# Rotated query and key heads turned by DMA transposes from SyncE in place of TensorE's, and x's later pieces issued one a tile

## The chip, the cores and the metric

The kernel runs on eight cores of one Trainium2 chip, all with the same program: a core holds half of one prompt (2,048 positions, with 384 ahead of them that the halves share) and 16 of the 128 decode sequences. Nothing is exchanged between cores. The metric is the device time of the slowest core, in microseconds.

## The reference

Two trunk layers. Each one has an attention part with two groups of heads beside each other, one output projection, and a gated convolutional feed-forward part:

```python
h = _rmsnorm(x, p['g_attn']) * (1 + sc_a) + sh_a
q, k, v, zu, zv = jnp.split(h @ p['w_in'], IN_SPLITS, axis=-1)
q = _rope(_rmsnorm(q.reshape(b, t, N_HEADS, HEAD_DIM), p['g_q']), pos)
k = _rope(_rmsnorm(k.reshape(b, t, N_KV_HEADS, HEAD_DIM), p['g_k']), pos)
...
a_out = attend(q, k, v, p['sinks'])
u = jax.nn.gelu(zu)
vg = _layernorm(jax.nn.gelu(zv).reshape(b, t, GMLP_GROUPS, GMLP_GW), p['ln_g'], p['ln_b'])
s_out = _spatial_gate(u, vg, p['w_s'], p['b_s'])
x = x + g_a * (jnp.concatenate([a_out, s_out], axis=-1) @ p['w_out'])
h = _rmsnorm(x, p['g_ffn']) * (1 + sc_f) + sh_f
hu = h @ p['w_ffn_in']
...
x = x + g_f * ((jax.nn.silu(gate) * up) @ p['w_ffn_out'])
```

There are 8 query heads and 2 key heads of 64 numbers, a window of 128 positions with a sink per head, a model width of 1024, and a feed-forward width of 2816. What the change touches is the way from the rotated q and k to the scores: the scores contract over the 64 numbers of a head, so these have to lie along the partitions.

## The kernel before

x stays in SBUF, transposed, as `XT` (128 x 8 x 2560, f32): 20 blocks of 128 positions, block 19 being the decode sequences. Layer 0 works on blocks 0 to 19, layer 1 on 1 to 19. The first block of a layer is `kv_only`: only its keys and values are wanted. Two blocks make a tile (ten tiles a layer; layer 1's last tile has one block). An attention stage over the tiles is followed by a feed-forward stage of three passes; the change lies in the attention stage.

The order of work is written out by hand: `layer_flow(l)` gives a list of steps (kind, object, argument), and each engine runs down the same list, taking up the kinds in which it has a part. So the position of a step in the list is its place in each engine's queue. For block i, the loop appends, shortened: `sc` 0 (scores against the previous block's keys), out-projections `wo` of the tile before, `sc` 1, for the first block of a tile `sq` (squares of the tile two ahead), `ada` (a pair of modulation products, in layer 0 two pairs of columns a block while they last), `qkv` of block i + 2, `tqk` of block i + 1, `pv`, `ss`/`on`/`qn`/`rope` of block i + 2 and block i, in the first block of a tile `nrm`, `zv` and `u` of the next tiles, then `to` and `z`.

The heads' way. TensorE projects q, k and v with positions on the partitions (`qkv`, line 488). ScalarE squares them (L927), VectorE sums and scales (L1090, L1095), and GpSimd multiplies by the gain, rotates (L1324 to L1328) and casts into one buffer `qkb` of 128 x 640 bf16 (L1332, signal `POOL_ROPE` "cast"). Then comes the step `tqk`: TensorE turns the five 128 x 128 pieces of `qkb` (four of query heads, one of key heads; only the last for a `kv_only` block) into a bank of PSUM (L600), and ScalarE copies the bank to `qkT[B.col % 4]` (L944, signal `ACT_QKT`). The scores (L624; L619 for the decode block against the cache) read `qkT`. The next block's cast waits until TensorE has read `qkb`.

```python
for c in range(4 if B.kv_only else 0, 5):
    ins = e.transpose(bank[:, c * 128:c * 128 + 128], qkb[:, c * 128:c * 128 + 128], idb[:])
ins.then_inc(*PE_TQK.up(B.n))
```

Two PSUM banks form a ring (`ps_ring`, the function `bank_of`): the steps `nrm`, `zv`, `u`, `tqk`, `wo` and `bias` take them in turn, and each waits in `ring_free` until the reader of the step two before it is done.

SyncE issues x in ten pieces of 1 MB (`load_x(i)`, L1389): 0 and 1 at the start, 2 after the weights of u are in, 3 to 9 one behind the other after the weights of q, k and v are in. Behind them it issues the identity `idf`, and then follows the steps: the stores of k and v (L1424, L1426) for blocks 18 and 19, and the store of gvs (L1429) at the step `xh` of block 19, which waits for the last of GpSimd's two extra products of that block (L1346, L1347). GpSimd issues the weight loads; the pairs of `w_ada` (L1259) go out at `ada`, two buffers in turn, each when TensorE has used the one before. The pair of a first block stands behind that block's layer norm (L1342, L1344) on GpSimd.

## Time and profile before

| | |
|---|---|
| median of 3 runs | 1747.12 us (1746.32 to 1749.58) |
| the profiled execution | 1746.86 us, of which the slowest core's span is 1745.0 us |
| spans of the cores | 1733.2 to 1745.0 us |
| TensorE busy in the span | 1584.3 us (91%) |
| VectorE, ScalarE, GpSimd busy | 1122.5, 985.2, 704.6 us |
| attention stage of layer 0, of layer 1 | about 96 to 400 us, about 932 to 1235 us |

The profile shows one execution on its slowest core, core 0. Times on a row count from the start of its span. TensorE's and its weight loads' rows stand as PE and PEld, VectorE as DVE, ScalarE as ACT, GpSimd as POOL, SyncE's queue as SPq. `sb_OV` is one large buffer of SBUF in which nearly all working tensors lie, so rows are told apart by their line.

### The profile page before, as it was taken

To read this page: it belongs to the slowest core of one execution; us is meant where nothing else is said; L and a number is where in the kernel's file an instruction comes from. 1 tells how busy PE (TensorE), PEld (TensorE's weight loads), DVE (VectorE), ACT (ScalarE), POOL (GpSimd) and SP (SyncE) were. 2 spreads that over 40 slices of the span, in tenths; PEclk is the share of its full clock that TensorE was granted. 3 is DMA by queue.
4 is the path that set the end of the run, shared out by engine and by line. 5 is a ranking of instruction groups with operands and counts; after the bars stand their busy time and mean duration, and the time that the engine had idled before them with its cause. 6 is when DMAs were issued, how large, how long until landed. Compare 5 with 4: busy or idle time off the path is not lost.

```text
span 1745.0 us, 32767 instructions; the slowest of 8 cores (1733.2 to 1745.0 us)
## 1 busy us (share of the span) xinstructions
PE 1584.3 (91%) x11572; PEld 1000.0 (57%) x11572; DVE 1122.5 (64%) x2227; ACT 985.2 (56%) x1792; POOL 704.6 (40%) x953
## 2 busy tenths in 40 slices
PE   1379899989999999999998899998999999999998
PEld 1146666655555555555554566665566666656665
DVE  0146666759973798469823666674898389738972
ACT  1357676656662567257714667665667256626750
POOL 2055666634440354024412566664344034404530
PEclk9679999989999999999999999998899999999999
DMA  9993442236754476538495022223476487638736
GB/s 166 193 245 68 73 74 50 30 70 101 136 102 79 81 127 102 90 58 138 77 180 102 14 37 38 38 25 74 88 137 110 83 161 130 112 67 164 128 71 131
DMA packets 61293, 172.23 MB, mean 99 GB/s; under 512 B 12992, under 2 KB 25792, under 8 KB 60112
## 3 DMA queue, kind: packets, MB, share of 16 engines
q0 software_dynamic: 43136, 142.86, 48.6%
q1 hardware_dynamic: 18000, 27.29, 5.4%
q8 instruction: 98, 1.61, 0.4%
q14 instruction: 59, 0.48, 0.1%
HBM read 301.47 MB, written 11.49 MB: 179 GB/s over the span
## 4 chain that ended last, share of the span: by engine, by line
PE 77%; DMA 8%; ACT 5%; DVE 4%; issue 4%; POOL 2%; ACTq 0%; DVEq 0%; POOLq 0%; SPq 0%
PE ps_ring L488 20%; PE ps_qkv L488 19%; PE ps_pv L747 17%; PE ps_scores L488 13%; PE ps_ring L689 5%; DMA sb_OV<-w_in_u 2%; DMA sb_XT<-xT 2%; DMA sb_OV<-w_ada 2%; DMA sb_OV<-w_ffn_out 1%; ACT sb_OV L851 1%; DVE sb_OV L1158 1%; PE ps_pv L488 1%; ACT sb_OV L918 1%; DVE sb_OV L1006 1%; PE ps_pv L641 1%
## 5 line engine op out<-in xcount | busy, mean ns | idle before, releaser
L1361 POOL TENSOR_TENSOR sb_OV<-sb_OV 128x368 bf16<-128x368 f32 (+2 forms) x264 | 260.7, 989 | 519.2 <-ACT sb_OV L881 436.0
L488 PE MATMUL ps_qkv<-sb_OV 128*128 128x370 bf16 (+4 forms) x2048 | 372.1, 337 | 16.4 <-DVE sb_OV L1095 13.9
L488 PE MATMUL ps_ring<-sb_OV 128*128 128x370 bf16 (+5 forms) x2312 | 371.8, 316 | 9.6 <-ACT sb_OV L807 5.3
L747 PE MATMUL ps_pv<-sb_OV 128*128 128x368 bf16 (+2 forms) x2112 | 346.8, 326 | 11.0 <-DVE sb_XT L1204 7.3
L488 PEld LDWEIGHTS ps_ring<-sb_OV 128*128 128x128 bf16 x2312 | 221.2, 98 | 145.7 <-issue 19.6
L488 PEld LDWEIGHTS ps_qkv<-sb_OV 128*128 128x128 bf16 x2048 | 203.6, 101 | 162.0 <-issue 40.3
L747 PEld LDWEIGHTS ps_pv<-sb_OV 128*128 128x128 bf16 x2112 | 207.6, 98 | 147.5 <-issue 17.6
L488 PE MATMUL ps_scores<-sb_OV 128*128 128x370 bf16 (+2 forms) x1408 | 241.5, 324 | 0.0
L488 PEld LDWEIGHTS ps_scores<-sb_OV 128*128 128x128 bf16 x1408 | 137.3, 98 | 89.6
L876 ACT ACTIVATE sb_OV<-ps_qkv,sb_small 128x368 f32<-128x368 f32 (+2 forms) x180 | 119.7, 666 | 104.6 <-PE ps_qkv L488 104.6
L876 ACT ACTIVATE sb_OV<-ps_ring,sb_small 128x368 f32<-128x368 f32 (+2 forms) x172 | 114.3, 667 | 105.9 <-PE ps_ring L488 105.9
L1204 DVE SCALAR_TENSOR_TENSOR sb_XT<-ps_pv,sb_MOD,sb_XT 128x368 f32<-128x368 f32 (+2 forms) x80 | 48.6, 611 | 188.0 <-PE ps_pv L747 188.0
L689 PE MATMUL ps_ring<-sb_OV 128*128 128x256 bf16 (+1 forms) x1280 | 150.0, 274 | 18.6 <-ACT sb_OV L953 13.2
L876 ACT ACTIVATE sb_OV<-ps_scores,sb_small 128x368 f32<-128x368 f32 (+2 forms) x176 | 116.6, 666 | 59.0 <-PE ps_scores L488 56.3
L689 PEld LDWEIGHTS ps_ring<-sb_OV 128*128 128x128 bf16 x1280 | 117.1, 101 | 46.2 <-issue 32.9
L881 ACT ACTIVATE sb_OV<-sb_OV 128x368 f32<-128x368 f32 (+2 forms) x264 | 133.9, 509 | 0.1
L1324 POOL TENSOR_TENSOR sb_OV<-sb_OV 128x640 f32<-128x640 f32 (+1 forms) x39 | 63.5, 1629 | 158.5 <-DVE sb_OV L1095 158.5
L1177 DVE SCALAR_TENSOR_TENSOR sb_OV<-ps_qkv,sb_small,sb_OV 128x368 f32<-128x368 f32 (+2 forms) x180 | 109.8, 610 | 10.4 <-ACT sb_OV L876 7.3
L1179 DVE SCALAR_TENSOR_TENSOR sb_OV<-ps_qkv,sb_small,sb_OV 128x368 f32<-128x368 f32 (+2 forms) x180 | 110.2, 612 | 6.4
L1177 DVE SCALAR_TENSOR_TENSOR sb_OV<-ps_scores,sb_small,sb_OV 128x368 f32<-128x368 f32 (+2 forms) x176 | 107.3, 610 | 9.5 <-ACT sb_OV L876 6.2
L1177 DVE SCALAR_TENSOR_TENSOR sb_OV<-ps_ring,sb_small,sb_OV 128x368 f32<-128x368 f32 (+2 forms) x172 | 104.9, 610 | 12.3 <-ACT sb_OV L876 9.2
L1342 POOL TENSOR_SCALAR sb_OV<-sb_OV 128x128 f32<-128x128 f32 x148 | 82.8, 568 | 73.9 <-DVE sb_OV L1068 73.9
(138 smaller groups left out, 1872.7 us busy)
## 6 DMA issues: line engine op xcount, KB each, us to landing
sb_OV<-w_ffn_in POOLq DMA_DIRECT2D x132, 512.0 KB, 6.2
sb_OV<-w_ffn_out POOLq DMA_DIRECT2D x48, 704.0 KB, 8.2
sb_OV<-w_ada POOLq DMA_DIRECT2D x48, 512.0 KB, 7.2
sb_XT<-xT SPq DMA_DIRECT2D x10, 1024.0 KB, 23.0
yT<-sb_XT SPq DMA_DIRECT2D x2, 2944.0 KB, 13.4
sb_OV<-w_out POOLq DMA_DIRECT2D x2, 2048.0 KB, 33.4
sb_OV<-w_in_q POOLq DMA_DIRECT2D x4, 768.0 KB, 35.3
sb_OV<-tables SPq DMA_DIRECT2D x2, 1152.0 KB, 26.1
```

Of the source, the lines that this page charges most:

```text
L488: ins = e.matmul(out, a, b, start=i == 0, stop=i == len(pairs) - 1)
L641: ins = e.matmul(PV[:, kv, h * 65:h * 65 + 65], P[:, kb, kv, h * 128:h * 128 + 128], vr[(B.col - 1 + kb) % NV][:, kv, 0:65], start=kb == 0 ...
L689: ins = e.matmul(bank_of(kind, X, arg)[:, c * N:c * N + N], WOUT[:, k, f0:f0 + 128], mixT[T.par][:, k, T.lo:T.W], start=k == 0, stop=k == 7)
L747: ins = e.matmul(PS[4 + u % 2][:, 0:B.OW], WD[n % NWD][:, f, :], actT[:, f, o:o + B.OW], start=f == 0, stop=f == NF - 1)
L876: e.activation(conv[half][A.turn(v) % NCV][:, 0:B.OW], ps[:, 2:B.N], AF.Identity, bias=conv_bT[:, l, j:j + 1], scale=conv_wT[:, l, 2, j:j ...
L881: e.activation(cg, cg, AF.Silu)._wait_ge(*DVE_CONV.at((A.n, w, 0, 0))).then_inc(*ACT_SILU.up((A.n, w)))
L1177: e.scalar_tensor_tensor(dst, ps[:, 1:B.N - 1], conv_wT[:, A.l, 1, j:j + 1], dst, ALU.mult, ALU.add)._wait_ge(*ACT_CONV.at((A.n, v, half)) ...
L1179: e.scalar_tensor_tensor(dst, ps[:, 0:B.N - 2], conv_wT[:, A.l, 0, j:j + 1], dst, ALU.mult, ALU.add)._wait_ge(*DVE_CONV.at((A.n, v, half, ...
L1204: e.scalar_tensor_tensor(xs, yb[:, 0:B.W], MOD[l][:, 40 + m, 0:1], xs, ALU.mult, ALU.add)._wait_ge(*PE_DOWN.at((A.n, u))).then_inc(*DVE_FX ...
L1324: e.tensor_tensor(qkn[:, c0:640], qkn[:, c0:640], gqk[:, c0:640], ALU.mult)._wait_ge(*DVE_QN.at(B.n)).then_inc(*POOL_ROPE.up((B.n, "g")))
L1342: ins = e.tensor_scalar(zg, zg, lnr[:, B.b, j:j + 1], lnb[:, B.b, j:j + 1], ALU.mult, ALU.add)
L1361: e.tensor_tensor(actT[:, f, o:o + B.OW], conv[0][i][:, 0:B.OW], conv[1][i][:, 0:B.OW], ALU.mult)._wait_ge(*ACT_SILU.at((A.n, v))).then_in ...
```

## The change

The step `tqk` leaves TensorE and ScalarE and becomes SyncE's: at its place in SyncE's run through the steps, SyncE waits for the cast of the block and issues five DMA transposes (one for a `kv_only` block) from `qkb` to `qkT`, with the signal `QKT_IN`, named `heads_turned`. The scores wait for `QKT_IN` of their block, and the next block's cast waits for it too. The ring of two banks loses the step. Where TensorE's transposes waited for the identity `idb`, its first transposes of mixed heads (`to`) do so now. SyncE issues only piece 3 of x ahead of the steps, and piece idx + 1 at the step `sq` of tile idx, for idx 3 to 8.

```diff
-        ring = [s for _, _, opening, steps in plans for s in opening + steps if s[0] in ("nrm", "zv", "u", "tqk", "wo", "bias")]
+        ring = [s for _, _, opening, steps in plans for s in opening + steps if s[0] in ("nrm", "zv", "u", "wo", "bias")]
...
@@ TensorE @@
-                    elif kind == "tqk":
-                        B = X
-                        if l == 0 and B is blks[0]:
-                            e.wait_ge(*IDB_IN.at(0))
-                        ring_free(kind, X, arg)
-                        bank = bank_of(kind, X, arg).bitcast(BF16)
-                        e.wait_ge(*POOL_ROPE.at((B.n, "cast")))
-                        for c in range(4 if B.kv_only else 0, 5):
-                            ins = e.transpose(bank[:, c * 128:c * 128 + 128], qkb[:, c * 128:c * 128 + 128], idb[:])
-                        ins.then_inc(*PE_TQK.up(B.n))
                     elif kind == "sc":
...
-                        e.wait_ge(*ACT_QKT.at(B.n))
+                        if kb == 0 and B.fi == 0:
+                            e.wait_ge(*QKT_IN.at(B.n - 1))
+                        e.wait_ge(*QKT_IN.at(B.n))
...
                     elif kind == "to":
                         B = X
+                        if l == 0 and B.fi == 0:
+                            e.wait_ge(*IDB_IN.at(0))
@@ ScalarE @@
-                    elif kind == "tqk":
-                        B, i, c0 = X, blks.index(X), 4 if X.kv_only else 0
-
-                        if i >= 4:
-                            e.wait_ge(*PE_SC.at((B.n - 3, 1)))
-                        e.activation(qkT[B.col % NQK][:, c0:5, :], heads(bank_of(kind, X, arg).bitcast(BF16)[:, c0 * 128:640], 5 - c0, 128), AF.Copy)._wait_ge(
-                            *PE_TQK.at(B.n)).then_inc(*ACT_QKT.up(B.n))
@@ GpSimd, the cast at L1332 @@
                         if i > 0:
-                            e.wait_ge(*PE_TQK.at(blks[i - 1].n))
+                            e.wait_ge(*QKT_IN.at(blks[i - 1].n))
@@ SyncE @@
-                    for i in range(3, 10):
-                        load_x(i)
+                    load_x(3)
                     e.dma_start(out=idf[:], in_=I["ident"][:, :]).then_inc(*IDF_IN.up(0, 16))
...
                 for kind, X, arg in steps:
-                    if kind == "rope" and X.out:
+                    if kind == "sq" and l == 0 and 3 <= X.idx < 9:
+                        load_x(X.idx + 1)
+                    elif kind == "rope" and X.out:
...
+                    elif kind == "tqk":
+                        i, c0 = blks.index(X), 4 if X.kv_only else 0
+                        if i >= 4:
+                            e.wait_ge(*PE_SC.at((X.n - 3, 1)))
+                        e.wait_ge(*POOL_ROPE.at((X.n, "cast")))
+                        for c in range(c0, 5):
+                            e.dma_start(out=qkT[X.col % NQK][:, c, :], in_=qkb[:, c * 128:c * 128 + 128], transpose=True).then_inc(*QKT_IN.up(X.n if c == 4 else (X.n, c), 16))
```

Lines of the changed kernel have other numbers: 488 is 489 there, 641 is 632, 689 is 682, and the transposes are issued on line 1420.

SyncE's queue before, in layer 0, from the last load ahead of x's later pieces to the stores of blocks 18 and 19:

```order
L1401 DMA sb_OV<-bs 8x1024
L1389 DMA sb_XT<-xT 128x8x256 x8
L1416 DMA sb_idf<-ident 128x128
L1424 DMA vp<-sb_OV 128x128
L1426 DMA kp<-sb_OV 128x128
L1424 DMA vs<-sb_OV 128x128
L1426 DMA ks<-sb_OV 128x128
```

Here x's pieces 2 to 9 (x8) stand together at the front. After, from the same load on, up to pieces 4, 5 and 6:

```order
L1387 DMA sb_OV<-bs 8x1024
L1375 DMA sb_XT<-xT 128x8x256 x2
L1401 DMA sb_idf<-ident 128x128
L1420 DMA_TRANSPOSE sb_OV<-sb_OV 128x128 x11
L1375 DMA sb_XT<-xT 128x8x256
L1420 DMA_TRANSPOSE sb_OV<-sb_OV 128x128 x10
L1375 DMA sb_XT<-xT 128x8x256
L1420 DMA_TRANSPOSE sb_OV<-sb_OV 128x128 x10
L1375 DMA sb_XT<-xT 128x8x256
```

Pieces 2 and 3 of x stay together; each later one stands behind the transposes of the first block of a tile, and behind each piece come the ten transposes of the next two blocks.

At the end of layer 0 the stores and transposes of blocks 18 and 19 in SyncE's queue stand like this after the change (the x25 are those of blocks 13 to 17, gvs is the store of block 19's v rows):

```order
L1420 DMA_TRANSPOSE sb_OV<-sb_OV 128x128 x25
L1411 DMA vp<-sb_OV 128x128
L1413 DMA kp<-sb_OV 128x128
L1420 DMA_TRANSPOSE sb_OV<-sb_OV 128x128 x5
L1411 DMA vs<-sb_OV 128x128
L1413 DMA ks<-sb_OV 128x128
L1423 DMA gvs<-sb_OV 128x512
L1420 DMA_TRANSPOSE sb_OV<-sb_OV 128x128 x5
```

The five transposes of block 19 stand last, behind the store of gvs.

TensorE's queue in the second block of a tile before, from the q/k/v projection over the transposes (L600), pv (L641) and an out-projection (L689) to the work on the mixed heads:

```order
L488 MATMUL ps_qkv<-sb_OV 128x512 x8
L488 MATMUL ps_qkv<-sb_OV 128x256 x8
L600 MATMUL ps_ring<-sb_idb,sb_OV 128x128 x5
L641 MATMUL ps_pv<-sb_OV 128x65 x16
L689 MATMUL ps_ring<-sb_OV 128x256 x16
L665 MATMUL ps_pv<-sb_idb,sb_OV 128x128 x4
L673 MATMUL ps_pv<-sb_OV 128x512
L675 MATMUL ps_pv<-sb_OV 128x128 x4
```

The transposes stand between the projection and pv. After:

```order
L489 MATMUL ps_qkv<-sb_OV 128x512 x8
L489 MATMUL ps_qkv<-sb_OV 128x256 x8
L632 MATMUL ps_pv<-sb_OV 128x65 x16
L682 MATMUL ps_ring<-sb_OV 128x256 x16
L658 MATMUL ps_pv<-sb_idb,sb_OV 128x128 x4
L666 MATMUL ps_pv<-sb_OV 128x512
L668 MATMUL ps_pv<-sb_OV 128x128 x4
```

Only the row with the five transposes is gone; pv stands right behind the projection. In ScalarE's queue the copy L944 leaves in the same way, between the copy of v (L933) and the scaling of x (L807).

## Rows read from the trace of the kernel before

**Rows 1.** The page, part 4: chain that ended last, shares of the span by engine.
```profile
PE 77%; DMA 8%; ACT 5%; DVE 4%; issue 4%; POOL 2%; ACTq 0%; DVEq 0%; POOLq 0%; SPq 0%
```

**Rows 2.** Windows, one tile of layer 1: stretch, length, busy us, clock, DMA share, GB/s.
```profile
1103.17:1131.01 27.84, 26.41 (x252) 18.50 (x253) 18.23 (x46) 20.17 (x35) 17.13 (x23) 1.00 0.20 36
```

**Rows 3.** The chain in that tile: start us, us, what.
```profile
1101.53 0.28 PE ps_ring L600 x5
...
1117.13 0.28 PE ps_ring L600 x5
...
1119.68 0.69 DVE sb_OV L1006
```

**Rows 4.** Time line of TensorE: start us, us, group, idle before it and its releaser.
```profile
1120.98 0.39 PE L624 MATMUL ps_scores<-sb_OV 64*128 64x512 bf16 x2
1122.28 1.91 PE L689 MATMUL ps_ring<-sb_OV 128*128 128x256 bf16 x16 [0.90 <-ACT sb_OV L953]
...
1138.92 0.39 PE L624 MATMUL ps_scores<-sb_OV 64*128 64x512 bf16 x2
...
1189.94 0.39 PE L624 MATMUL ps_scores<-sb_OV 64*128 64x512 bf16 x2
```

**Rows 5.** Groups by line: count, busy us, mean ns, idle before them.
```profile
L600 PE MATMUL ps_ring<-sb_idb,sb_OV 128*128 128x128 bf16 x187 | 17.3, 223 | 2.0 <-POOL sb_OV L1332 2.0
...
L944 ACT ACTIVATE sb_OV<-ps_ring 128x640 bf16<-128x640 bf16 x37 | 26.2, 709 | 0.6 <-PE ps_ring L600 0.6
```

**Rows 6.** Time line of TensorE at the start of layer 0's tiles.
```profile
96.07 4.22 PE L488 MATMUL ps_ring<-sb_OV 128*128 128x512 bf16 x11 [0.40 <-ACT sb_OV L944]
```

**Rows 7.** Time line of GpSimd: the casts of rotated heads.
```profile
168.75 0.72 POOL L1332 CAST sb_OV<-sb_OV 128x640 bf16<-128x640 f32 x1
...
1109.57 0.72 POOL L1332 CAST sb_OV<-sb_OV 128x640 bf16<-128x640 f32 x1
...
1126.89 0.72 POOL L1332 CAST sb_OV<-sb_OV 128x640 bf16<-128x640 f32 x1
...
1137.40 0.72 POOL L1332 CAST sb_OV<-sb_OV 128x640 bf16<-128x640 f32 x1
...
1181.64 0.72 POOL L1332 CAST sb_OV<-sb_OV 128x640 bf16<-128x640 f32 x1
```

**Rows 8.** SyncE's first issue, and DMA issues: count, KB each, us to landing.
```profile
1.06 0.39 SPq L1394 DMA_DIRECT2D sb_OV<-cT  x1
...
vp<-sb_OV SPq DMA_DIRECT2D x2, 64.0 KB, 1.6
...
vs<-sb_OV SPq DMA_DIRECT2D x2, 64.0 KB, 4.5
```

**Rows 9.** Start of layer 0: SyncE's piece 3, its landing, block 1's cast and scores.
```profile
60.02 23.39 SPq L1389 DMA_DIRECT2D sb_XT<-xT  x1
...
sb_XT<-xT SPq DMA_DIRECT2D x1, 1024.0 KB, 35.3
...
90.36 0.72 POOL L1332 CAST sb_OV<-sb_OV 128x640 bf16<-128x640 f32 x1
...
104.79 0.39 PE L624 MATMUL ps_scores<-sb_OV 64*128 64x512 bf16 x2
```

**Rows 10.** The chain in layer 0: pairs of w_ada loads, start us, us.
```profile
112.79 12.66 DMA sb_OV<-w_ada
...
178.92 8.68 DMA sb_OV<-w_ada
```

**Rows 11.** Last blocks: SyncE's store of gvs and ScalarE's second exponential, layers 0, 1.
```profile
368.21 0.33 SPq L1429 DMA_DIRECT2D gvs<-sb_OV  x1
...
374.09 1.01 ACT L918 ACTIVATE sb_OV<-ps_scores 128x1024 bf16<-128x1024 f32 x1
...
1200.12 0.33 SPq L1429 DMA_DIRECT2D gvs<-sb_OV  x1
...
1208.50 1.00 ACT L918 ACTIVATE sb_OV<-ps_scores 128x1024 bf16<-128x1024 f32 x1
```

More of the change, by code:

```diff
@@ L421, in build_nc @@
         WOUT_IN, TAB_IN, WST_IN, BRW_IN, BST_IN = (sig(n) for n in ("w_out_in", "tables_in", "wst_in", "brow_in", "bstage_in"))
+        QKT_IN = sig("heads_turned")
         KTC_IN, VC_IN, CC_IN = sig("cache_k_in"), sig("cache_v_in"), sig("cache_conv_in")
@@ L429, in build_nc @@
         PE_MOD, DVE_MOD = sig("pe_mod"), sig("dve_mod")
-        PE_BIAS, PE_NRM, PE_ZV, PE_U, PE_QKV, PE_TQK, PE_SC, PE_PV, PE_OT, PE_TO, PE_Z, PE_WO = (
-            sig("pe_" + n) for n in ("bias", "nrm", "zv", "u", "qkv", "t_qk", "scores", "pv", "t_sample", "t_o", "z", "wout"))
-        ACT_SQ, ACT_RSTD, ACT_H, ACT_GZ, ACT_U, ACT_LN, ACT_P, ACT_SQK, ACT_V, ACT_RS, ACT_QKT, ACT_OS, ACT_MIX = (
-            sig("act_" + n) for n in ("sq", "rstd", "h_a", "gz", "u", "ln", "p", "sqk", "v", "rs", "qk_t", "sample_o", "mix"))
+        PE_BIAS, PE_NRM, PE_ZV, PE_U, PE_QKV, PE_SC, PE_PV, PE_OT, PE_TO, PE_Z, PE_WO = (
+            sig("pe_" + n) for n in ("bias", "nrm", "zv", "u", "qkv", "scores", "pv", "t_sample", "t_o", "z", "wout"))
+        ACT_SQ, ACT_RSTD, ACT_H, ACT_GZ, ACT_U, ACT_LN, ACT_P, ACT_SQK, ACT_V, ACT_RS, ACT_OS, ACT_MIX = (
+            sig("act_" + n) for n in ("sq", "rstd", "h_a", "gz", "u", "ln", "p", "sqk", "v", "rs", "sample_o", "mix"))
         DVE_WST, DVE_BIAS, DVE_XR, DVE_HS, DVE_LN, DVE_LNB, DVE_MASK, DVE_ON, DVE_SS, DVE_QN, DVE_VF, DVE_GATE, DVE_X = (
@@ L513, in ring_free @@
                     e.wait_ge(*ACT_U.at((X2.n, a2)))
-                elif k2 == "tqk":
-                    e.wait_ge(*ACT_QKT.at(X2.n))
                 elif k2 == "bias":
```

## Prediction

> **What bounds the kernel now.** Read first the chain that ended last [rows 1]: TensorE holds 77% of it, so a change counts by what it does to TensorE's queue. Then a tile of the attention stage [rows 2]: 27.84 us, TensorE busy 26.41 us at a granted clock of 1.00 (2.4 GHz), ScalarE 20.17, GpSimd 17.13, the DMA engines at 0.20 of their time. What is taken from another engine pays only where TensorE waits for it.
>
> The pieces of the chain in such a tile [rows 3] show where it waits. In the first block of a tile (transposes at 1101.53) it runs through, from the q/k/v projection over pv into the zv and u products. In the second (1117.13) it leaves TensorE: after the projection it goes to VectorE (1119.68) and over ScalarE back at 1122.28, where the time line shows 0.90 us of idle, ended by ScalarE's copy of mixed heads [rows 4]. That detour starts when the projection ends, at 1117.13, and no transpose lies on it: ScalarE reads the projection's banks, VectorE sums squares, normalises o and scales x.
>
> **What goes.** 187 transposes of 223 ns [rows 5] overlap, five taking 0.28 us of the chain [rows 3]. In a first block this is gained: TensorE does the next thing at once, and the engines fed by it move with it. In a second block pv, an out-projection and the scores come 0.28 us sooner, but the detour does not, so the idle of 0.90 becomes 1.18: nothing. There are nine such first blocks a layer (those with zv and u products behind them): 18 x 0.28 = 5.0 us gained.
>
> ScalarE's 37 copies of 709 ns [rows 5] go too, worth nothing in the steady state: in the second block the copy stood before a scaling that waits for VectorE anyway. Only at the start of a layer does TensorE wait for that copy, 0.40 us [rows 6], since the bank that zv wants was the transposes'; the second layer starts likewise: 0.8 us gained. Without the transposes in the ring, each user waits for an older user of its bank, never a later one; no new wait there.
>
> **What comes: a batch of five transfers.** Call L the time from the end of GpSimd's cast to the landing of the fifth transpose. Two engines wait on L, TensorE twice a tile and GpSimd once [rows 7, 4]:
> - The first block's cast ends at 1109.57 + 0.72 = 1110.29; its scores start at 1120.98: 10.7 us of cover.
> - The second's ends at 1127.61; its scores are due at 1138.92: 11.3 us.
> - The next cast overwrites the buffer that the batch reads. It is due at 1137.40: 9.8 us. GpSimd holds that cast, and behind it the layer norm and weight loads, until the batch has landed.
>
> With L over 9.8 that cast starts at 1127.61 + L, its batch lands at 1127.61 + L + 0.72 + L, and is due a tile after 1120.98, at 1148.82. So two batches fit a tile up to L = 10.25; above it each tile grows by 2 x (L - 10.25).
>
> No row shows a DMA transpose. From below: SyncE's issue of a 128-row transfer takes 0.39 us and a 64 KB store alone lands in 1.6 [rows 8]: 5 x 0.39 + 1.6 = 3.6 us. From above: five that don't overlap, each at the 4.5 us that such a store took beside weight loads: 22.5 us. I take five without overlap at the unloaded 1.6 and one issue, L = 5 x 1.6 + 0.39 = 8.4: each moves half the bytes of that store, but is cut more finely.
>
> Of this the Trainium skill says, in "VectorE: DVE Perf Modes", § The three transpose paths, that a 128x128 bf16 transpose through the DMA crossbar takes 1309 ns against 390 on TensorE; five would be an estimated 6.5 us, and the sum would be that of the cheap case below. Its § Rules for kernel authors would leave this transpose to TensorE where PSUM will do; the price of that here is the 0.28 us a batch above.
>
> In steady tiles L = 8.4 is covered. At the end of layer 1, where the last tile is one block, a cast ends at 1182.36 and its scores start at 1189.94 [rows 7, 4]: 7.6 us. Lost: 0.8 us.
>
> **The last block of each layer.** SyncE goes through the steps in order, and ahead of block 19's transposes stands the store of gvs, which waits for GpSimd's last two products. Before, it is issued at 368.21 and at 1200.12 [rows 11], some us after the cast, which those products follow on GpSimd. The batch goes out behind it, at 368.54, and lands at 376.9. Then come the scores of the cache (0.4), their exponential (1.0), the scores of the block (0.4) and the second exponential, at 378.8 in place of 374.09 [rows 11]; pv waits for that, and the next stage for pv. Lost: 4.7 us. In layer 1: 1200.45 + 8.4 + 1.8 = 1210.7 in place of 1208.50, lost: 2.2. Both grow one to one with L.
>
> **The start of layer 0.** SyncE's x piece 3 is issued at 60.02, holds the queue for 23.4 us and lands 35.3 us later, at 95.3 [rows 9]. Block 0's single transpose is issued behind it and lands at some 95.3 + 1.6, about 97. Block 1's cast, at 90.36 before, waits for that and ends near 97.7; its batch lands at 106.1, where the scores were to start at 104.79 [rows 9]. That is 1.3 us late; ScalarE has a table to load before it can use them, so I put down 0.8 lost.
>
> **x one piece a tile.** Before, seven pieces were queued from 60 us on, and beside them the pair of w_ada loads issued at 112.79 took 12.66 us against 8.68 for a later one [rows 10], 4.0 us more, on the chain. Now only piece 4 can be under way there, and I take half back: 2.0 us gained. Against it: pieces 5 to 9 go out each behind a first block's batch. The cast ends at 169.47 [rows 7], the pair of w_ada loads follows at 178.92 and is on the chain for 8.68 us [rows 10]. A piece has the bytes of one load of the pair, so at least 4.3 us; issued at 169.47 plus SyncE's time for five transposes (2 to 7 us) it is partly still landing when the pair starts. That costs between 0 and 4.0 us each; I take 0.6 on five: 3.0 lost. x itself is never late: the square that wants a piece comes a whole tile after the step that issues it.
>
> **Sum.** - 5.0 - 0.8 + 0.8 + 4.7 + 2.2 + 0.8 - 2.0 + 3.0 = + 3.7 us. On the profiled execution's own 1746.86 us that is 1750.6. That run is 0.3 us under the median of 1747.12, on which it is 1750.8. I say 1751.
>
> **Rivals.**
> - The batch is cheap (not slower). At L = 5.5 no batch is late but layer 0's last (5.5 - 3.7 = 1.8 lost), and the pieces of x are out of the weight loads' way: - 5.0 - 0.8 - 2.0 + 1.8 = - 6.0, 1741. It decides below L = 6.5. For it speaks the lower bound, and DMA engines four fifths idle [rows 2].
> - The batch is too long. It decides at L = 10.25, that is at 2.05 us a transpose: TensorE stands before scores in every tile, 2 us a tile for each us of L, with some 16 steady tiles 32 us. L = 11 gives 24 us, and 4 x 2.6 = 10 at the starts and ends: 1785; the upper bound over 400 us more. Against it: 1.9 us of cover over my L. For it: the second block's batch runs while GpSimd's weight loads are in flight, which is how a 64 KB store came to 4.5 us and x's piece to 35.3. The Trainium skill, "DMA: Bandwidth & Descriptors", § Rules for kernel authors, would have many small transfers gathered into one, as under 64 KB it is mostly overhead; each of these has 32 KB. By that rule this rival is the time.
> - The pieces of x cost more beside the w_ada pairs: the full 4.0 on all five is 17 us more than I put down, 1768; half of it 1758. It decides where a piece is issued later than about 5 us after the cast. For it: the pair at 178.92 ends on the chain, without slack. Against it: SyncE's issue is short in [rows 8].
> - The change doesn't do what it says: the first blocks' 0.28 us turn up in a wait as the second blocks' do. Then 1756. The chain speaks against it [rows 3].
>
> **How the numbers follow.** Forecast (L from 6.5 to 10.25): 43%, its own range 1744 to 1757. Cheap batch: 25%, 1738 to 1744. Batch too long: 24%, 1758 and up. x beside the weights: 5%, 1755 to 1768. No effect: 3%. Below 0.2% (3.5 us) a measurement of this kernel can't tell a change from none. Faster by more than that, under 1743.6, is nearly all of the cheap case: 0.23. Within it, up to 1750.6: the rest of that and a little under half of the forecast, 0.22. Slower: 0.55. The range reaches from 1739, L near 5, to 1785, L = 11.
>
> **What would show it.** L itself: the issue and landing of the transposes, and whether TensorE's scores wait for a DMA. If L is under 9.8, no wait before scores in steady tiles; pv stands right behind the projection, the idle before the first out-projection of a tile is 1.2 us in place of 0.90, and a tile such as the one in [rows 2] takes 27.6 us. In each layer's last tile TensorE's scores wait for a transpose issued right behind gvs. GpSimd's cast of block 1 starts near 97 us in place of 90.4. The w_ada pair after 112 us lands within 10.7 us. I am wrong if a transpose takes over 2 us, or if the weight loads make it do so in layer 0 alone: then the waits stand before scores there, and not in layer 1's last tiles, which load no w_ada.

## The result and the profile after

The changed kernel takes 1781.53 us (1779.08 to 1782.94) beside 1746.72 us before (1746.01 to 1749.58): ratio 1.0195, 95% interval 1.0177 to 1.0212, 34.8 us slower by the medians. The forecast was 1751, range 1739 to 1785. The profiled execution spans 1779.0 us on core 0, before 1745.0.

The chain of work that ended last, page of the kernel after, by engine and by line:

```profile
PE 71%; DMA 11%; SPq 5%; POOL 4%; issue 3%; DVE 3%; ACT 3%; another core or an unknown queue 0%; DVEq 0%; ACTq 0%; POOLq 0%
PE ps_qkv L489 18%; PE ps_ring L489 17%; PE ps_pv L740 16%; PE ps_scores L489 13%; DMA sb_OV<-sb_OV 5%; PE ps_ring L682 4%; DMA sb_OV<-w_ada 3%; SPq L1420 3%; DMA sb_XT<-xT 2%; SPq L1375 2%; POOL sb_OV L1328 1%; DMA sb_OV<-w_ffn_out 1%; DVE
```

Against [rows 1], TensorE falls from 77% to 71%, and SyncE's queue, with 0% before, has 5%: the transposes, as transfers (`sb_OV<-sb_OV`) and as issues (L1420), are on the path with 8%. The instructions of L1420 with their durations, who waited for them (us, times) and their time from issue to landing:

```profile
L1420 SPq DMA_TRANSPOSE sb_OV<-sb_OV x187: 1094/1232/2772, 93.1 to 1235.1; - x187
...
  PE ps_scores L615: 27.8, 9
  POOL sb_OV L1318: 19.3, 8
  PE ps_scores L610: 13.7, 2
...
DMA to landing us min/median/max: 2.2/2.7/12.6
```

By the medians a transpose holds SyncE's queue for 1.23 us and has landed 2.7 us after its issue began; but one landed only after 12.6. TensorE waited 27.8 + 13.7 = 41.5 us before scores, in eleven places only. So it is not a cost of every tile. Where it lies, stage by stage, by the starts of the norm's products (operand `sb_ones`) in TensorE's time line, on each kernel's slowest core, in us (worked out as differences of starts; the last column is the difference of the medians over all eight cores of the same two executions):

| stage | before | after | difference | median of cores |
|---|---|---|---|---|
| layer 0, up to the norm of the fourth tile | 131.7 | 137.8 | +6.1 | +6.5 |
| its six steady tiles | 178.0 | 190.5 | +12.5 | +7.4 |
| its end, up to the third 392-column group of the FFN | 91.4 | 101.7 | +10.3 | +11.2 |
| the FFN, and layer 1 up to its second norm | 521.6 | 521.2 | -0.4 | -1.3 |
| layer 1's first tiles, up to the fourth norm | 65.1 | 66.5 | +1.4 | +3.4 |
| its six steady tiles | 169.6 | 165.6 | -4.0 | -3.9 |
| its end, up to the norm on `ps_pv` | 67.2 | 80.5 | +13.3 | +9.9 |
| the rest | 520.5 | 515.3 | -5.2 | -3.0 |

Rounded, the differences of the slowest cores make the 34.0 us. One core's stage is uncertain by some us: layer 0's six tiles take 174.8 to 182.0 us on the eight cores before, and 182.0 to 190.5 after. The last line isn't shown to be an effect of the edit: the granted clock there was 0.98 before and 1.00 after, the eight cores of the kernel before take 515.4 to 522.2 us, and in the kernels below the slowest core takes between 515.2 and 520.5. Up to the third norm of layer 0, ahead of the first scores, the kernel after is 3.0 us later already (97.6 against 94.6; the runs below lie from 93.7 to 95.5). The kernel `gvs_last` below has the same batches up to there and reaches that norm at 94.6, so these 3 us aren't theirs.

**A steady tile of layer 1.** Windows of the kernel after (columns as in [rows 2]), and the same tile in TensorE's time line, from the zv product over the second block's projection and first out-projection to the next zv product:

```profile
1102.72:1130.02 27.30, 25.61 (x243) 17.88 (x242) 18.69 (x48) 18.97 (x33) 17.64 (x25) 1.00 0.30 53
```

```profile
1102.52 7.11 PE L489 MATMUL ps_ring<-sb_OV 128*128 128x512 bf16 x48
...
1113.64 2.76 PE L489 MATMUL ps_qkv<-sb_OV 128*128 128x512 bf16 x16
...
1120.35 0.39 PE L615 MATMUL ps_scores<-sb_OV 64*128 64x512 bf16 x2
1121.55 1.91 PE L682 MATMUL ps_ring<-sb_OV 128*128 128x256 bf16 x16 [0.81 <-ACT sb_OV L939]
```

The kernel before, from the same projection to the next zv product, with ScalarE's copy of the turned heads beside it:

```profile
1114.37 2.76 PE L488 MATMUL ps_qkv<-sb_OV 128*128 128x512 bf16 x16
...
1129.96 1.04 PE L488 MATMUL ps_ring<-sb_OV,sb_ones 128*128 128x256 bf16 x8
...
1130.16 0.71 ACT L944 ACTIVATE sb_OV<-ps_ring 128x640 bf16<-128x640 bf16 x1
...
1131.01 7.11 PE L488 MATMUL ps_ring<-sb_OV 128*128 128x512 bf16 x48
```

27.30 us against 27.84 [rows 2], and no wait for a DMA before the scores. From the second block's projection to the out-projection it is 1121.55 - 1113.64 = 7.91 us; before, 1122.28 [rows 4] - 1114.37 = 7.91 too. So the second block's transposes were worth nothing, as worked out. The gain of 0.54 has three parts. From the out-projection to the norm's products it is 0.28 (7.68 before, 7.40 after): the first block's transposes. From the norm's products to the zv product it is 0.17 (1129.96 to 1131.01, after 1128.95 to 1129.83): before, the zv product waited for ScalarE's copy, which ends at 1130.87, since it takes the bank that the transposes had. In all six tiles it starts 0.14 or 0.15 us behind the end of that copy; in `mid_l1` below this stretch is 1.05 us in the last tile with a copy and 0.87 in the first one without. The last 0.08, from the zv product to the second block's projection, has no cause shown. The DMA share rose from 0.20 to 0.30.

Six tiles at 0.54 would be 3.2 us, not 4.0. The rest is the clock. On each of the eight cores of the kernel before, two of the six tiles take 29.2 to 29.4 us and the others at most 27.9; after, only one takes over 28.8. Windows over one such tile before and over the same tile after (columns as in [rows 2]):

```profile
1072.77:1102.13 29.36, 27.95 (x259) 19.00 (x256) 18.95 (x47) 20.17 (x36) 18.92 (x26) 0.94 0.21 37
...
1074.35:1101.65 27.30, 25.62 (x248) 17.90 (x245) 18.19 (x45) 18.97 (x34) 17.55 (x25) 1.00 0.29 52
```

The granted clock is 0.94 against 1.00, and the difference 2.06 us, some 1.6 more than in a usual tile. Why the second slow tile is gone no run isolates. One of the other tiles gains nothing (27.86 and 27.85); the kernel after waits 0.76 us for a batch in it.

**Layer 0's steady tiles** grew by 2 us each. The chain there, after:

```profile
154.83 11.09 DMA sb_OV<-w_ada
...
187.09 10.00 DMA sb_OV<-w_ada
...
219.80 10.60 DMA sb_OV<-w_ada
```

Issues of SyncE and GpSimd ahead of the first of them:

```profile
152.92 0.59 SPq L1375 DMA_DIRECT2D sb_XT<-xT  x1
...
154.22 1.15 POOL L1245 DMA_DIRECT2D sb_OV<-w_ada  x2
```

x's piece goes out 1.3 us ahead of the pair, since the batch of the first block, 7 us of SyncE's queue, stands before it, and the pair takes 10 to 11 us against 8.68 [rows 10], in every tile. TensorE's granted clock over the six tiles fell from 0.98 to 0.94, so the products behind a wait can cost more too: the 16 of the out-projection at 158.04 take 3.57 us after, where those at 152.14 before take 1.91.

**The ends of the layers.** SyncE, GpSimd and TensorE at the end of layer 0 after: the last batch but one, the w_ffn_in loads beside it, the scores that wait for it, then the last batch behind gvs:

```profile
364.04 6.80 SPq L1420 DMA_TRANSPOSE sb_OV<-sb_OV  x5
364.72 2.73 POOL L1252 DMA_DIRECT2D sb_OV<-w_ffn_in  x5 [0.76 <-PE ps_ring L489]
...
382.34 0.61 PE L615 MATMUL ps_scores<-sb_OV 64*128 64x512 bf16 x2 [7.72 <-DMA sb_OV<-sb_OV]
...
389.66 0.33 SPq L1423 DMA_DIRECT2D gvs<-sb_OV  x1
390.14 6.20 SPq L1420 DMA_TRANSPOSE sb_OV<-sb_OV  x5
...
397.72 0.61 PE L610 MATMUL ps_scores<-sb_OV 64*128 64x32 bf16 x32 [5.09 <-DMA sb_OV<-sb_OV]
```

The five of 364.04 need 18.3 us until the scores can start at 382.34; the five of 390.14, with no load beside them, 7.6. That is a second suspect besides the order behind gvs, and the experiments part them. In layer 1 the last batch but one is long too (issued at 1190.69, scores at 1204.99), beside two 512 KB loads of the cache (L1303 and L1304, issued at 1192.51 and 1194.29).

### The profile page after: what moved, and what is told of

It is laid out like the page before. It is cut to its first block, busy times and chain, and to the rows that moved or that the text cites. A ratio compares the mean times of both kernels' runs of the same rounds, so it can differ in the third digit from the quotient of the medians.

```text
span 1779.0 us, 32504 instructions; the slowest of 8 cores (1760.9 to 1779.0 us)
## 1 busy us (share of the span) xinstructions
PE 1576.3 (89%) x11385; PEld 992.6 (56%) x11385; DVE 1118.9 (63%) x2227; ACT 962.8 (54%) x1753; POOL 701.8 (39%) x953
## 3 DMA queue, kind: packets, MB, share of 16 engines
q1 hardware_dynamic: 47920, 33.44, 7.3%
## 4 chain that ended last, share of the span: by engine, by line
PE 71%; DMA 11%; SPq 5%; POOL 4%; issue 3%; DVE 3%; ACT 3%; another core or an unknown queue 0%; DVEq 0%; ACTq 0%; POOLq 0%
PE ps_qkv L489 18%; PE ps_ring L489 17%; PE ps_pv L740 16%; PE ps_scores L489 13%; DMA sb_OV<-sb_OV 5%; PE ps_ring L682 4%; DMA sb_OV<-w_ada 3%; SPq L1420 3%; DMA sb_XT<-xT 2%; SPq L1375 2%; POOL sb_OV L1328 1%; DMA sb_OV<-w_ffn_out 1%; DVE sb_OV L1144 1%; ACT sb_OV L844 1%; PE ps_pv L489 1%
## 5 line engine op out<-in xcount | busy, mean ns | idle before, releaser
L489 PEld LDWEIGHTS ps_ring<-sb_OV 128*128 128x128 bf16 x2312 | 221.6, 98 | 145.0 <-issue 22.2
L682 PE MATMUL ps_ring<-sb_OV 128*128 128x256 bf16 (+1 forms) x1280 | 158.3, 283 | 16.7 <-ACT sb_OV L939 11.0
L682 PEld LDWEIGHTS ps_ring<-sb_OV 128*128 128x128 bf16 x1280 | 121.8, 105 | 48.4 <-issue 31.2
L911 ACT ACTIVATE sb_OV<-ps_scores 128x1024 bf16<-128x1024 f32 x74 | 75.2, 1017 | 68.6 <-PE ps_scores L615 62.6
```

The costliest lines, as they stand in the source:

```text
L489: ins = e.matmul(out, a, b, start=i == 0, stop=i == len(pairs) - 1)
L682: ins = e.matmul(bank_of(kind, X, arg)[:, c * N:c * N + N], WOUT[:, k, f0:f0 + 128], mixT[T.par][:, k, T.lo:T.W], start=k == 0, stop=k == 7)
L911: e.activation(P[:, arg, :, :], S[:, :, :], AF.Exp, scale=0.125)._wait_ge(*PE_SC.at((B.n, arg))).then_inc(*ACT_P.up((B.n, arg)))
```

## The experiments

Eleven kernels in twelve runs and three groups, each group beside runs of the kernel before on the same chip (1743.6, 1744.9 and 1745.9 us). Ratios are to those. The stage lengths are taken as above.

### What do x's pieces cost alone?

All heads stay with TensorE; only x's later pieces go out one a tile. In the first kernel behind the layer norm of a tile, which is where the pair of w_ada loads starts; in the second right behind the cast. `x_at_pair`:

```diff
-                    for i in range(3, 10):
-                        load_x(i)
+                    load_x(3)
...
+                    if kind == "sq" and l == 0 and 3 <= X.idx < 9:
+                        e.wait_ge(*POOL_LNA.at(tiles[X.idx - 2].full[0].n))
+                        load_x(X.idx + 1)
```

> The kernel before, TensorE's transposes and all, with one thing of the change: x's pieces 4 to 9 are issued one a tile, each when the layer norm of the tile's first block is done, which is 1.3 us ahead of the pair of w_ada loads on GpSimd. In the changed kernel's trace a piece goes out at that moment (152.92, the pair at 154.22), and five tiles of layer 0 (from the norm at 137.9 to that at 301.1) take 14.5 us more than before. If x beside the pair is the cause, this kernel shows the same w_ada pieces of some 10 to 11 us on its chain in place of 8.3 and is 10 to 16 us slower than the kernel before, 1757 to 1763. If the transposes themselves slow the weight loads, it is within 3 us of before, 1744 to 1750.

`x_at_cast`, with the wait

```diff
+                        e.wait_ge(*POOL_ROPE.at((tiles[X.idx - 2].blks[0].n, "cast")))
```

> As the run above, but a piece of x is issued at once when GpSimd's cast of that block is done, some 8.8 us ahead of the pair of w_ada loads. If the cost is the overlap with the pair and nothing else of x, the piece (about 6 us) has landed by then: 1743 to 1749, with w_ada pieces of 8 to 9 us on the chain and the early relief of the pair at 112.8 us. If any later x costs, it is as slow as the run above.

Measured: 1.0105 (1.0012 to 1.0199) and 0.9976 (0.995 to 1.0002). Repeated in more rounds the second is faster than before:

> The kernel with x's pieces behind the cast and every head turned by TensorE, once more in more rounds: 0.9976 if its gain is real, 1.000 if not.

Measured: 0.9970 (0.9958 to 0.9982). The chains of layer 0, first x at the pair, then x at the cast:

```profile
111.43 12.57 DMA sb_OV<-w_ada
...
146.76 12.82 DMA sb_OV<-w_ada
...
182.73 13.04 DMA sb_OV<-w_ada
```

```profile
144.72 9.54 DMA sb_OV<-w_ada
...
175.88 9.49 DMA sb_OV<-w_ada
...
207.15 9.53 DMA sb_OV<-w_ada
```

The same bytes, issued 8.4 us ahead of the pair (135.70 and 144.11) in place of 1.2 us (144.93 and 146.16), make the pair 3.3 us shorter; at the cast the piece had landed by 142.82, before the pair went out. Over the later tiles the gap is smaller (10.37, 9.19 and 9.72 us at the pair, 9.53, 8.93 and 8.51 at the cast). At the pair the six tiles take 195.9 us (before: 178.0), at the cast 181.7 and 178.2 in the two runs; as medians of the eight cores 191.3, 178.9 and 175.5 against 177.6. At the cast the pair of 12.66 us at the start [rows 10] has also left the chain: the fourth norm starts at 127.5 and 127.9 instead of 131.7. At the pair it has not, 12.57 us at 111.43, with piece 4 of x issued at 109.28 beside it. So x's new place explains the long tiles of layer 0 without one DMA transpose. Where on the way the 0.3% of the second kernel arise is less sure: on the slowest cores 5.2 us of the difference stand in the rest, which varies by itself; by the medians of the cores layer 0's tiles end 3.3 and 5.8 us sooner than before.

### What do transposes cost where x is out of the way?

Only layer 1 turned by DMA (`l1_only`), with x, gvs and layer 0 as before:

```diff
+        def turned(B):
...
+            return B.l == 1
```

> Layer 0 as in the kernel before (TensorE's transposes, all of x up front), only layer 1's batches on SyncE. In the changed kernel's trace layer 1's attention stage takes 307.9 us against 297.2. If that is layer 1's own (start under the load of w_out, the last two blocks), this is some 10.7 us slower than before: 1757. If it is a consequence of what layer 0 left behind, 1747 or under. Its steady tiles should take 27.3 us.

Measured: 1.0065 (1.0038 to 1.0093), 11 us; its six steady tiles take 165.5 us, its end 79.1. Then without the starts and ends, in layer 1 and in both layers:

```diff
-            return B.l == 1
+            return B.l == 1 and 4 <= i <= 16
```

> Only blocks 4 to 16 of layer 1 are turned by DMA; x, the gvs store, layer 0 and both ends of layer 1 are as before. Theory (a batch is hidden in the steady tiles and the loss of the changed kernel comes from the starts, the ends and x): each of the six and a half steady tiles of layer 1 takes 27.3 us in place of 27.84, as in the trace of the changed kernel, so 3.5 us less, ratio 0.998. Rival 1 (only first blocks' 0.28 us counts, as predicted): 1.8 us less, 0.999. Rival 2 (a batch costs something wherever it stands): the tiles take 27.9 or more and the ratio is 1.000 or above.

```diff
-            return B.l == 1
+            return 4 <= i <= 16
```

> The same in both layers, blocks 4 to 16 of layer 0 too, with x's pieces queued up front as before. Theory (in layer 0 the tiles of the changed kernel grew by some 2.5 us each because x's pieces ran beside the w_ada loads, not because of the transposes): tiles of layer 0 as before, 28.8 us or a little less, no w_ada wait over 9 us, ratio 0.996 to 0.998. Rival (batches issued beside w_ada loads are late in layer 0, or hold the w_ada loads up): the tiles of layer 0 take 30 us or more and the ratio is 1.004 or above.

Measured: 0.9985 (0.9975 to 0.9995) and 0.9992 (0.9983 to 1.0002). Layer 1's six tiles take 165.5 and 165.6 us against 169.6; in every kernel of this study with a single batch there they take 165.3 to 165.8, in every one without 169.5 or 169.6. Layer 0's six tiles take 174.9 us in `mid_both` against 178.0: TensorE waits for a batch there up to 1.99 us in a tile, but on the whole the batches beside the w_ada loads cost nothing. The loss is all at the starts, at the ends and in x. Of the 4.0 us that layer 1's tiles gain, a part goes again at its end, which takes 71.2 us in `mid_l1` against 67.2 (medians of the cores 71.1 and 68.5). That `mid_both` isn't better than `mid_l1` has no cause shown; the intervals overlap.

The counter-test puts x's pieces one a tile into `mid_both`, where SyncE issues them behind a batch:

> The same with blocks 4 to 16 of layer 0 turned too; there x's piece now goes out behind the batch of the first block, as in the changed kernel. Theory (x beside the w_ada pair costs, the transposes don't): tiles 4 to 8 of layer 0 are again 31 to 34 us long with w_ada waits of 10 us, 8 to 12 us lost, ratio 1.003 to 1.006. Rival (x's pieces were only harmful together with a late start): 0.996.

Measured: 1.0050 (1.0031 to 1.0069), six tiles of 193.4 us. Issues of SyncE and GpSimd, then the chain:

```profile
141.84 0.56 SPq L1402 DMA_DIRECT2D sb_XT<-xT  x1
...
142.91 1.15 POOL L1272 DMA_DIRECT2D sb_OV<-w_ada  x2
```

```profile
143.53 12.72 DMA sb_OV<-w_ada
...
178.96 10.54 DMA sb_OV<-w_ada
```

### The ends: the order behind gvs, or the loads beside the batch?

`gvs_last` issues the last batch of each layer ahead of the store of gvs:

```diff
-                    elif kind == "xh" and X.samp:
-                        e.wait_ge(*POOL_GVS.at((l, "b")))
-                        e.dma_start(out=O["gvs"][l * 128:(l + 1) * 128, :], in_=gz[X.fi % 2]).then_inc(*OUT_GV.up(l, 16))
+                        if X.samp:
+                            e.wait_ge(*POOL_GVS.at((l, "b")))
+                            e.dma_start(out=O["gvs"][l * 128:(l + 1) * 128, :], in_=gz[X.fi % 2]).then_inc(*OUT_GV.up(l, 16))
```

> The changed kernel with block 19's five transposes ahead of the store of gvs in SyncE's queue, in both layers. Its cast is done at about 383.0 and 1220.4 in the changed kernel's trace, the first transpose issued at 390.1 and 1230.1. The prediction's sum had 4.7 + 2.2 = 6.9 us for this: then 1781.5 - 6.9 = 1774.6. If the last tile is by now wholly bound by this batch, the whole 7.1 + 9.7 = 16.8 us come back: 1764.7. If ScalarE's and VectorE's feed-forward work takes over as the last wait, as it was in the kernel before, it lies between, nearer the first.

Measured: 1.0195 (1.0114 to 1.0275), an interval too wide to tell 7 us from none; so the stages must tell. Layer 1's end takes 80.6 us (after: 80.5), layer 0's 100.1 (after: 101.7). SyncE, GpSimd and TensorE at layer 1's end:

```profile
1217.38 2.73 POOL L1279 DMA_DIRECT2D sb_OV<-w_ffn_in  x5
1217.52 7.14 SPq L1447 DMA_TRANSPOSE sb_OV<-sb_OV  x5
...
1236.35 0.61 PE L628 MATMUL ps_scores<-sb_OV 64*128 64x32 bf16 x32 [8.72 <-DMA sb_OV<-sb_OV]
```

The batch now goes out right behind its cast, but beside the w_ffn_in loads, and the scores start 18.8 us after its issue, with a wait of 8.72 us where the kernel after waits 8.59 behind gvs. What was won in order was lost in landing. In layer 0 the last batch goes out at 382.40 and has landed at 389.61, and its scores no longer wait for it; but the batch before it, beside the loads, now holds the scores up for 10.28 us in place of 7.72. `clear_end` in addition moves those loads behind the two gvs products:

```diff
-                    elif kind == "u" and X is tiles[-1] and arg == 1:
-                        e.wait_ge(*PE_QKV.at(tiles[-2].blks[-1].n))
-                        e.wait_ge(*PE_U.at((X.n, 1)))
-                        for f in range(NWG):
-                            load_up(l, 0, f)
...
+                            e.wait_ge(*PE_QKV.at(tiles[-2].blks[-1].n))
+                            e.wait_ge(*PE_U.at((tiles[-1].n, 1)))
+                            for f in range(NWG):
+                                load_up(l, 0, f)
```

> The changed kernel with the last batch of each layer ahead of the gvs store, and with GpSimd's six first w_ffn_in loads moved behind its two gvs products, so that the last two batches of a layer run without them. Theory (a batch is long where 512 KB weight loads are in flight): block 19's batch lands within 9 us of its cast, where it took 19 us in the kernel with the gvs store moved alone, the end of each layer is 6 to 10 us shorter than there, and the ratio is 1.008 to 1.013 in place of 1.0195. Rival (the batches at the end are long for another reason): landings of 8 to 14 us as before, ratio 1.018 or above.

Measured: 1.0104 (1.0086 to 1.0122), as the theory had it. The interval touches that of `gvs_last`, but the stages part the two: over the eight cores layer 1's end takes 70.7 to 71.9 us against 74.0 to 80.8, layer 0's 91.5 to 94.5 against 99.1 to 102.0. The same place:

```profile
1208.30 6.20 SPq L1446 DMA_TRANSPOSE sb_OV<-sb_OV  x5
...
1216.58 2.74 POOL L1279 DMA_DIRECT2D sb_OV<-w_ffn_in  x5
...
1218.24 0.57 PE L628 MATMUL ps_scores<-sb_OV 64*128 64x32 bf16 x32
```

No wait for a DMA is left before these scores. Layer 1's end takes 71.0 us, within the 67.2 to 71.2 of the kernels whose end is TensorE's; layer 0's end takes 92.1 against 100.1 in `gvs_last`, though a wait of 5.1 us for its last batch is left. So the same five transposes land late beside 512 KB weight loads and not without them: that is shown by moving the loads alone. The loads take about as long either way: from the first issue to the last landing 17.3 us in layer 0 after, 18.1 in `clear_end`.

### How much room is there for a batch?

`l1_twice` is `gvs_last` with each batch of layer 1's middle issued twice:

```diff
+                        if l == 1 and 4 <= i <= 16:
+                            e.wait_ge(*PE_SC.at((X.n - 2, 1)))
+                            for c in range(c0, 5):
+                                e.dma_start(out=qkT[(X.col + 1) % NQK][:, c, :], in_=qkb[:, c * 128:c * 128 + 128], transpose=True).then_inc(*QKT_IN.up((X.n, "again", c), 16))
```

> The kernel with the gvs store moved, and in layer 1 each batch of blocks 4 to 16 is issued twice, so that ten transposes follow a cast; the result is the same. Theory (two engines wait on a batch, and a tile has room for two of 10.25 us): the time from cast to last landing rises from about 8 us to 1.1 + 9 x 1.25 + 2.4 = 14.8, and each steady tile of layer 1 grows by 2 x (14.8 - 10.25) = 9 us, to 36 us, 50 to 60 us in all. Rival 1 (TensorE waits once a tile, since the batches of a tile overlap): 4.5 us a tile, 25 to 30 us in all. Rival 2 (the cover is larger than worked out, a tile stays at 27.3): no change.

Measured: one run of 1812.04 us, 33 over what the ratio of `gvs_last` makes of this group's before (1744.9 x 1.0195 = 1778.9); layer 1's six tiles take 196.3 us against 165.8. TensorE's waits for transposes in these tiles, then GpSimd's casts:

```profile
1071.03 0.61 PE L633 MATMUL ps_scores<-sb_OV 64*128 64x512 bf16 x2 [4.45 <-DMA sb_OV<-sb_OV]
...
1104.01 0.61 PE L633 MATMUL ps_scores<-sb_OV 64*128 64x512 bf16 x2 [4.35 <-DMA sb_OV<-sb_OV]
```

```profile
1054.58 0.72 POOL L1345 CAST sb_OV<-sb_OV 128x640 bf16<-128x640 f32 x1
1071.52 0.72 POOL L1345 CAST sb_OV<-sb_OV 128x640 bf16<-128x640 f32 x1
1088.33 0.72 POOL L1345 CAST sb_OV<-sb_OV 128x640 bf16<-128x640 f32 x1
```

From the cast's end, 1055.30, to the scores at 1071.03 are 15.7 us, 0.9 more than expected. A tile takes 1104.01 - 1071.03 = 33.0 us, 5.7 more than 27.3, and TensorE waits once in it. From the first block's scores to the end of the next first block's cast, 1089.05, are 18.0 us, before 1138.12 - 1120.98 = 17.1 [rows 7, 4]. So a tile is L plus 17 to 18 us, which makes it grow about one for one, not two for one, above an L of about 10. The slope is worked out from this one L; no second one was run. The second block's cast has moved: it starts 0.5 us after the first block's scores, before 5.9 us after them, since it doesn't wait for them. That gives the second batch 5.4 us more room. Rival 1 of the expectation (TensorE waits once a tile) was the right one; it had 25 to 30 us in all, and the six tiles grew by 30.5.

### Can x go first?

`x_first` is `clear_end` with x's piece right behind the cast of a first block, ahead of its batch:

```diff
-                    if kind == "sq" and l == 0 and 3 <= X.idx < 9:
-                        load_x(X.idx + 1)
...
+                        if l == 0 and 1 <= X.T.idx <= 6 and X is X.T.blks[0]:
+                            load_x(X.T.idx + 3)
```

> As the kernel with the w_ffn_in loads moved (ratio 1.0104), and x's pieces 4 to 9 are issued on SyncE right behind the cast of a tile's first block, ahead of its transposes, in place of behind them. Theory A (x's piece beside the w_ada pair is what made the tiles of layer 0 long, and a piece alone lands in 7 us): the w_ada wait falls from 10 to 9.5 us or less, the tiles of layer 0 take 31 us or less, ratio about 1.005. Theory B (a batch beside a 1 MB load is as long as beside weight loads): the landing of the last transpose of each such batch rises from 2.4 to 8 us, TensorE waits some 4 us before the scores of each first block, and the ratio is 1.015 or more.

Measured: 1.0121 (1.0094 to 1.0148), between the two theories and no better than `clear_end`; the six tiles take 185.2 us against 186.4 (medians of the cores 182.4 and 185.2). The chain in layer 0 has one w_ada row left, and TensorE's time line has a wait for a batch in its place:

```profile
248.38 8.49 DMA sb_OV<-w_ada
```

```profile
220.81 0.61 PE L633 MATMUL ps_scores<-sb_OV 64*128 64x512 bf16 x2 [7.08 <-DMA sb_OV<-sb_OV]
```

In layer 0 something is beside something else in either order: what the w_ada pair gets back, a batch loses.

### A version that beats both

`mid_l1_x` keeps what paid: layer 1's blocks 4 to 16 by DMA, and x at the cast, with no transposes in layer 0's queue.

> Candidate for the best: blocks 4 to 16 of layer 1 turned by DMA, and x's pieces one a tile behind the cast of a first block, no transposes by DMA in layer 0. If the two gains add up (0.9985 and 0.9976 measured apart): 0.996. If the second was noise: 0.9985.

Measured: 1735.53 us, 0.9954 (0.9941 to 0.9968), 8 us faster than before. The fourth norm of layer 0 starts at 125.8, and layer 1's six tiles take 165.3 us: the two gains add up.

## Why the prediction was right or wrong

That the change is slower was right, and 1781.5 lies in the range; 1751 was 30 us too low, and most of the loss lies where the working had put only small terms. That the range held it is in part luck: its upper end of 1785 was drawn for a batch that is late in every tile (L = 11), and no steady tile of layer 1 was like that.

- **A first block's 0.28, a second's nothing.** The second half is right to the hundredth (7.91 us in both kernels). A tile takes 27.30 and not 27.6, six of them 4.0 us less and not 6 x 0.28 = 1.7. The step that failed is the one that put ScalarE's copies at nothing in the steady state: the zv product waited 0.17 us a tile for the first block's copy, because it takes the transposes' bank. The working had this wait only at a layer's start. Some 1.6 us more are the second slow tile, a clock that no term had. The idle before the out-projection was to be 1.2; it is 0.81, with more of the wait ahead of o's transposes instead (0.54 on VectorE's L1072, before 0.27 on L1086).
- **L = 8.4.** In the clear it is less: in layer 0's last batch 7.6 us from the first issue to the scores. In a steady tile of layer 1, with a w_ada load issued at 1102.59, it is more, from 1099.58 to some 9.8 us later, where GpSimd's second cast stands 0.47 us for it:

```profile
1098.86 0.72 POOL L1318 CAST sb_OV<-sb_OV 128x640 bf16<-128x640 f32 x1
...
1109.50 0.72 POOL L1318 CAST sb_OV<-sb_OV 128x640 bf16<-128x640 f32 x1 [0.47 <-DMA sb_OV<-sb_OV]
```

  GpSimd's cover was 9.45 us there, not quite enough for it, and TensorE's was enough: the tile is 27.30. In the first two steady tiles of layer 1 TensorE waited, too, 1.07 and 0.76 us before scores, where the prediction had no wait. L isn't built as thought, either: SyncE holds its queue for 1.23 us a transpose and the landings overlap, where I took five landings one after another. The page of the Trainium skill named in the prediction ("VectorE: DVE Perf Modes", § The three transpose paths) has 1309 ns for one transpose by DMA; the 1.23 us of queue are near that, while the landing comes 2.2 us or more after the start of the issue.
- **Taking one L for the whole kernel was the step that failed.** But for the batch behind gvs in layer 0 (5.09 us), the long waits stood where loads were beside the batch: it took 18.3 us in layer 0's end beside w_ffn_in, 14.4 (cast end 1190.62, scores 1204.99) in layer 1's beside the cache's loads. The rival of the long batch named the cause, but put it into every tile. It also looked at the w_ada loads alone, of which layer 1's last tiles have none; the loads that told were others, and those tiles have them. For w_ffn_in the cause is shown by `clear_end`; for the cache's loads and for the starts it is argued from the landings.
- **The last blocks** (4.7 and 2.2, and 0.8 for layer 1's last tile) cost 10.3 and 13.3 us. That the last batch goes out behind gvs is what the rows show, yet it is little of the cause: ahead of gvs it is as late in layer 1, and in layer 0 its wait goes but the end is only 1.6 us shorter. The term named the queue; the runs name the w_ffn_in loads.
- **The start of layer 0** (0.8) cost 6.1 us, 3.0 of it before the first batch matters, and those not by the batches; `gvs_last` has 4.1 in all. The block 1 cast came at 98.74, close to the 97 foretold, but the batches behind it were late, 6.19 and 4.81 us at the scores of blocks 1 and 2. Layer 1's start was to gain 0.4 and lost 1.4 (3.4 by the medians of the cores).
- **The relief of 2.0** for the pair at 112.79 was too small where it shows at all: `x_at_cast` starts its tiles 4.2 us sooner. In the kernel after, the late batches took its place.
- **x beside the w_ada pairs** (3.0, at most 17 more): the six tiles lost 12.5 us in place of a sum of 1.3, and 17.9 in `x_at_pair`. The term was mis-sized. A piece was said to have the bytes of one load of the pair; it has those of both, 1024 KB against two of 512, and out of the pair's way it took 7.1 us to land (135.70 to 142.82 in `x_at_cast`), not 4.3. Its condition, a piece later than 5 us after the cast, was met: 152.92 against a cast that ends at 145.91, 7.0 us. Besides, the working had SyncE's time as 2 to 7 us and then priced the piece as if it were near the lower end.
- **Two for one above L = 10.25**: the threshold holds (about 10), the slope is one for one by the one L that was run.

## What to carry to other kernels

A transfer that takes over work in the stream of a busy engine has two prices, the hold on its queue and its landing, and the second has to be read at each place where other loads are in flight, not once for a quiet one. Here the landing decided. Loads beside a batch did no harm where the next use was some 10 us off and one or two of them ran, as in the steady tiles; where five stood beside it at a layer's end, they did. So keep such batches to stretches whose cover exceeds the landing beside the loads that run there, or move the loads. A transfer that is only moved in a queue should be costed by what starts within its landing time; 7 us sooner against the loads turned a loss of 1% into a gain of 0.3%.

## What was not expected of the hardware

The same five transposes, from issue to landing (min, median, max), first `clear_end`'s last batch of layer 0 with no weight load beside it, then `gvs_last`'s last batch of layer 1 beside five w_ffn_in loads:

```profile
DMA to landing us min/median/max: 2.2/2.3/2.4
```

```profile
DMA to landing us min/median/max: 7.6/11.1/12.8
```

Without the loads all land alike; beside them the fastest takes three times as long, although each moves only 32 KB. The last of such a batch landed with the last of the loads: at 382.21 and 381.98 in layer 0 after, at 1236.11 and 1235.91 in `gvs_last`. The packets of the hardware queue rose from 18000 to 47920, 160 a transpose:

```profile
q1 hardware_dynamic: 47920, 33.44, 7.3%
```

Large transfers hold each other up as well: 1 MB of x beside a pair of 512 KB loads made the pair 3.3 us longer. The Trainium skill, "DMA: Bandwidth & Descriptors", § Queues, rings and completion order, has each DMA engine go round between its queues packet by packet, which would make a queue of many small packets slow beside one of large ones; the landings here agree with it, but no run here shows the order of packets.
